# Summing each attention head's squares with one TensorE matmul over 128 rows, with GpSimd adding the row of denominators

## The chip, the core and the metric

The program runs on one core of a Trainium2 chip. Its time is the device time of one execution in microseconds, before against after the change, each as the median of several runs; three runs of the kernel before gave 2710.17 to 2711.34 us. The core has TensorE (PE in the rows), VectorE (DVE), ScalarE (ACT), GpSimd (POOL) and a queue on SyncE (SP) that issues the transfers. They run side by side and wait for each other by semaphores.

## The reference

Two layers of an encoder over 1024 tokens of width 1024. What matters here is the end of the attention: each of 8 heads gives an output of 64 values per token, and each head's output is normalized by itself before the next projection.

```
o = lax.map(one_block, (qn, qr))                       # softmax(q k) v, per head
attn = o.transpose(1, 0, 2, 3, 4).reshape(b, s, h * V_HEAD_DIM)
mix = concat([group_rms_norm(attn, g_attn_out[i], N_HEADS),   # y * rsqrt(mean(y*y) + EPS) * g, per head
              group_rms_norm(conv, g_conv_out[i], CONV_GROUPS)])
x = x + rms_norm(mix @ w_out[i], g_post_mix[i])
```

## The kernel before, in words

Every product runs with its operands split in a high and a low part (fp32r), and three matmuls of 128x512 (high x high, low x high, high x low; lines L1136 to L1138) give one product. The attention stage of a layer goes through 8 heads; a head has 8 blocks of 128 queries. For a block, TensorE makes the scores, VectorE their minima (`least`, L2387), ScalarE the exponentials (`exp`, L1866, with the sum of each row as its accumulator), TensorE turns the result over (`turn`, L1345), ScalarE copies the high part (`high`, L1654, tile `pth`), VectorE takes the low part (`low`, L2394, tile `ptl`), and TensorE multiplies with the values (`pv`, L1369 and L1370).

A head's output is not divided by the softmax denominator. With the exponential's sum D of a token, the norm of o/D needs sum(o*o) + 64*EPS*D*D, so that D*D takes the place of the constant in the root. For each head and each half `t` of the tokens, 32 times in a run, this chain follows:

- `out`: ScalarE copies half of the sum (tile `of`), `sum`: VectorE adds the other half (L2408).
- `square`: ScalarE squares it into 64 rows of `sq` (L1896). The other 64 rows hold the denominators' term, the same row 64 times over. It comes from GpSimd (D*D, L2683), VectorE (`den`, L2402 and L2404), four small stores to memory and one load that spreads the row over 64 partitions (L1075).
- `sq_high`: ScalarE copies the high part of all 128 rows, `sq_low`: VectorE takes the low part. In heads 0 to 6 they go to a slot of `wh` and `wl`, in head 7 to `yh` and `yl`.
- `var`: two matmuls on TensorE, one with the high and one with the low part (L1175, L1176), sum the 64 squares and one row of the denominators.
- `ln` and `r`: ScalarE takes the logarithm (L1913) and the exponential of minus half of it (L1917). `scale`: VectorE multiplies (L2419). `y`: ScalarE copies the high part (`yh` or `hh`), VectorE the low part. SyncE stores them to memory.

The order of the steps on TensorE, ScalarE and VectorE is written out by hand in three tables, `ATT_PE`, `ATT_ACT` and `ATT_DVE`, which each head runs through once. In `high.0.6.1` the first number is the head counted from the current one (0 this one, -1 the one before, 1 the next) and the others are block and half. A step for a head that does not exist is left out, so head 7 has no steps of a next head (no `kv`, `k`, `v`, `q`). Steps called `last` run in head 7 only: they split a unit of the next stage's weights (ScalarE the high part, VectorE the low part, 128x1024). After head 7 the tables run once more with only the -1 steps left, and then the projection of the mix follows, with `var` of the last head and half between its products. In both layers the tables are the same.

Of the kernel before, what the change touches and what calls it, by code (L numbers as in the profile page):

```python
# [218 lines left out]
turn.0.4.1 score.0.7 pv.0.1.0 pv.0.1.1 turn.0.5.0 turn.0.5.1 mix.0.0 q.1.1 turn.0.6.0 turn.0.6.1 mix.0.1  # L219
score.1.0 pv.0.2.0 turn.0.7.0 turn.0.7.1 mix.1.0 var.0.0 pv.0.2.1 score.1.1  # L220
""")

ATT_ACT = steps("""
high.0.0.0 high.0.0.1 exp.0.1 y.-1.0 v.1.0 k.1.0 last.7.1 exp.0.2 high.0.1.0 high.0.1.1 exp.0.3 v.1.1 k.1.1
out.-1.1 high.0.2.0 high.0.2.1 square.-1.1 sq_high.-1.1 unit.0 last.6.0 high.0.3.0 high.0.3.1 exp.0.4 ln.-1.1
last.7.2 exp.0.5 v_turned.1 high.0.4.0 high.0.4.1 r.-1.1 q.1.0 exp.0.6 y.-1.1 high.0.5.0 high.0.5.1 exp.0.7
out.0.0 high.0.6.0 high.0.6.1 square.0.0 last.7.3 sq_high.0.0 q.1.1 high.0.7.0 high.0.7.1 exp.1.0 ln.0.0 r.0.0
""")

ATT_DVE = steps("""  # L230
scale.-1.0 low.0.0.0 low.0.0.1 least.0.2 k.1.0 last.7.1 least.0.3 low.0.1.0 low.0.1.1 y.-1.0 k.1.1 sum.-1.1
low.0.2.0 low.0.2.1 sq_low.-1.1 least.0.4 low.0.3.0 low.0.3.1 den.0.0 least.0.5 unit.0 last.6.0 last.7.2
v_turned.1 least.0.6 q.1.0 low.0.4.0 low.0.4.1 scale.-1.1 least.0.7 q_low.1.0 low.0.5.0 low.0.5.1 q.1.1
sum.0.0 low.0.6.0 low.0.6.1 den.0.1 last.7.3 sq_low.0.0 least.1.0 q_low.1.1 low.0.7.0 low.0.7.1 y.-1.1
least.1.1
""")
# [231 lines left out]
def encoder(nc, x_in, w_units, w_head, p_in, gains, table, consts, out):  # L468
# [8 lines left out]
    def sem(name):  # L477
        return ctx.enter_context(nc.semaphore(name))
# [7 lines left out]
    with ctx:  # L486
# [386 lines left out]

        def square_parts(h):

            return (wh[:, 1, 0:4, :], wl[:, 1, 0:4, :]) if h < HEADS - 1 else (yh[:, :], yl[:, :])

# [54 lines left out]
        def _(sp):  # L932
# [82 lines left out]
            for L in range(DEPTH):  # L1015
# [53 lines left out]
                def load_sums(h, t):  # L1069

                    O = (L * HEADS + h) * 2 + t
                    sp.wait_ge(den_out, 64 * O + 64)
                    if O:
                        sp.wait_ge(o_ln, O)
                    sp.dma_start(sq[rows(1 - h % 2), 0, :], sums[O:O + 1].partition_broadcast(V_DIM)).then_inc(den_in, 16)  # L1075

# [56 lines left out]
        def _(pe):  # L1133
# [82 lines left out]
            for L in range(DEPTH):  # L1216
# [430 lines left out]
        def _(act):  # L1647
# [115 lines left out]
            for L in range(DEPTH):  # L1763
# [128 lines left out]
                def output_squares(h, a, t):  # L1892

                    O = (L * HEADS + h) * 2 + t
                    act.wait_ge(o_sum, O + 1)
                    nc.scalar.activation(sq[rows(a), 0, :], of[rows(a), :], ACT.Square).then_inc(o_sq, 1)  # L1896

                def high_of_squares(h, t):
                    O = (L * HEADS + h) * 2 + t
                    act.wait_ge(o_sq, O + 1)  # L1900
                    act.wait_ge(den_in, 16 * O + 16)
                    if (h, t) == (0, 0):
                        act.wait_ge(in_out, (L + 1) * len(IN_OUTS))
# [239 lines left out]
        def _(dve):  # L2143
# [98 lines left out]
            for L in range(DEPTH):  # L2242
# [386 lines left out]
        def _(pool):  # L2629
# [14 lines left out]
            for L in range(DEPTH):  # L2644
# [164 lines left out]
```

## Time and profile before

| what | before |
|---|---|
| time, median of 3 runs | 2710.78 us (2710.17 to 2711.34) |
| the profiled execution's own time | 2710.23 us |
| its span in the profile | 2708.4 us |
| TensorE busy in the span | 2693.3 us, 99% |
| VectorE, ScalarE, GpSimd busy | 2042.0, 1402.3, 302.2 us |
| attention stage of layer 0, about 225 to 495 us | TensorE 268.0, VectorE 235.1, ScalarE 224.9, GpSimd 5.5 us of 270 |

The profile is one execution; times in rows are microseconds from the span's start, durations in us or ns as marked. TensorE's matmuls overlap, so that a matmul that is listed with 0.39 us may start 0.23 us after the one ahead of it. The granted clock is 1.0 in all stages.

### The profile page before, as it was taken

Reading aid. Unit: us, or ns where it says so; the run is one execution under the profiler, and the core shown is the slowest. Engines: PE = TensorE matmul, PEld = TensorE weight load, DVE = VectorE, ACT = ScalarE, POOL = GpSimd, SP = SyncE. Lnnn points to the kernel's source line nnn. Section 1 sums busy time; section 2 is a strip of 40 time slices with the busy share of each in tenths; the row PEclk is TensorE's granted clock in tenths of the full one; section 3 lists DMA queues with packets and bytes.
Section 4 is the critical chain, followed back from the end, with each engine's and each line's share of the span. In section 5 each row is a group of like instructions: output and inputs, shape, how many; then the busy total and the mean of one; then the engine's idle time right before and its main releaser. Section 6 shows DMA issues by size and latency. Waiting matters only on the chain.

```text
span 2708.4 us, 34693 instructions
## 1 busy us (share of the span) xinstructions
PE 2693.3 (99%) x12854; PEld 2242.7 (83%) x12854; DVE 2042.0 (75%) x2767; ACT 1402.3 (52%) x2410; POOL 302.2 (11%) x329
## 2 busy tenths in 40 slices
PE   9999999999999999999999999999999999999999
PEld 7888888888888888888888888888888888888886
DVE  5468888476787777798866788893867787777986
ACT  5337888564333333356644478884633333333464
POOL 0230000001112111110003200000011111111000
PEclk9999999999999999999999999999999999999999
DMA  4211112531111111133232111133311111111422
GB/s 166 78 69 40 34 34 72 185 109 70 63 48 55 39 58 52 63 117 117 86 119 73 60 41 34 29 134 129 140 46 48 63 47 55 39 56 54 148 94 78
DMA packets 85943, 206.19 MB, mean 76 GB/s; under 512 B 8976, under 2 KB 37776, under 8 KB 84752
## 3 DMA queue, kind: packets, MB, share of 16 engines
q1 hardware_dynamic: 85776, 203.97, 22.4%
q8 instruction: 103, 1.69, 0.2%
q14 instruction: 64, 0.52, 0.1%
HBM read 172.42 MB, written 31.52 MB: 75 GB/s over the span
## 4 chain that ended last, share of the span: by engine, by line
PE 93%; DVE 4%; ACT 1%; issue 1%; DMA 0%; SPq 0%; DVEq 0%; ACTq 0%
PE ps L1136 28%; PE ps L1138 28%; PE ps L1137 27%; PE ps L1345 4%; PE ps L1370 2%; PE ps L1369 2%; DVE nm L2387 1%; DVE wl L2148 1%; PE ps L1175 1%; PE ps L1176 1%; DVE xf L2202 0%; DVE ptl L2394 0%; PE ps L1310 0%; DVE hl L2184 0%; DVE tmp L2178 0%
## 5 line engine op out<-in xcount | busy, mean ns | idle before, releaser
L1136 PE MATMUL ps<-hh,wh 128*128 128x512 f32 x2160 | 845.1, 391 | 2.3 <-DVE hl L2184 2.2
L1138 PE MATMUL ps<-hh,wl 128*128 128x512 f32 x2160 | 840.6, 389 | 0.0
L1137 PE MATMUL ps<-hl,wh 128*128 128x512 f32 x2160 | 840.5, 389 | 0.0
L1654 ACT ACTIVATE wh<-raw 128x256 fp32r<-128x256 f32 (+2 forms) x510 | 319.2, 631 | 437.7 <-PE ps L1138 310.0
L2148 DVE TENSOR_TENSOR wl<-raw,wh 128x256 fp32r<-128x256 f32 (+2 forms) x510 | 380.1, 758 | 148.7 <-ACT wh L1654 148.4
L1136 PEld LDWEIGHTS ps<-hh,wh 128*128 128x128 f32 x2160 | 405.6, 188 | 88.3 <-DVE wl L2148 3.1
L1137 PEld LDWEIGHTS ps<-hl,wh 128*128 128x128 f32 x2160 | 405.6, 188 | 85.4 <-issue 1.9
L1138 PEld LDWEIGHTS ps<-hh,wl 128*128 128x128 f32 x2160 | 405.5, 188 | 84.3
L2575 DVE TENSOR_TENSOR xf<-xf,ps 128x1024 f32<-128x1024 f32 x280 | 337.7, 1216 | 35.3 <-PE ps L1138 33.8
L1136 PE MATMUL ps<-hx,wh 128*128 128x512 f32 x448 | 174.4, 389 | 0.5 <-DVE xf L2575 0.5
L1137 PE MATMUL ps<-hx,wh 128*128 128x512 f32 x448 | 174.3, 389 | 0.0
L1138 PE MATMUL ps<-hx,wl 128*128 128x512 f32 x448 | 174.3, 389 | 0.0
L2394 DVE TENSOR_TENSOR ptl<-ps,pth 128x512 fp32r<-128x512 f32 x256 | 164.0, 681 | 8.4 <-ACT pth L1654 7.6
L1654 ACT ACTIVATE pth<-ps 128x512 fp32r<-128x512 f32 x256 | 140.1, 594 | 47.4 <-PE ps L1345 45.2
L2387 DVE TENSOR_REDUCE nm<-ps 128x1 f32<-128x1024 f32 x128 | 155.5, 1215 | 1.4 <-PE ps L1138 1.1
L1866 ACT ACTIVATE pr<-ps,nm 128x1024 f32<-128x1024 f32 x128 | 142.7, 1115 | 14.8 <-DVE nm L2387 13.1
L2701 POOL TENSOR_TENSOR spare<-raw 128x256 f32<-128x256 f32 x56 | 42.8, 764 | 871.9 <-DMA raw<-w_units 871.9
L1345 PE MATMUL ps<-cst,pr 128*128 128x128 f32 x1024 | 137.9, 274 | 1.1 <-DVE ptl L2394 1.1
L1345 PEld LDWEIGHTS ps<-cst,pr 128*128 128x128 f32 x1024 | 116.3, 140 | 14.5 <-issue 2.8
L1369 PE MATMUL ps<-pth,vv 128*128 128x256 f32 x512 | 128.1, 284 | 0.0
L1370 PE MATMUL ps<-ptl,vv 128*128 128x256 f32 x512 | 127.2, 283 | 0.0
L1691 ACT ACTIVATE sq<-xf 128x512 f32<-128x512 f32 x168 | 103.1, 623 | 46.4 <-DVE accy L2178 21.0
(241 smaller groups left out, 4310.8 us busy)
## 6 DMA issues: line engine op xcount, KB each, us to landing
raw<-w_units SPq DMA_DIRECT2D x170, 512.0 KB, 3.4
raw<-w_units SPq DMA_DIRECT2D x112, 256.0 KB, 2.9
x_mid<-xf SPq DMA_DIRECT2D x4, 2048.0 KB, 8.0
xf<-x_mid SPq DMA_DIRECT2D x4, 2048.0 KB, 7.8
hh<-mix_hi SPq DMA_DIRECT2D x14, 512.0 KB, 6.3
hl<-mix_lo SPq DMA_DIRECT2D x14, 512.0 KB, 7.4
stage<-w_head SPq DMA_DIRECT2D x16, 320.0 KB, 3.3
mix_hi<-cyh SPq DMA_DIRECT2D x8, 512.0 KB, 2.6
```

The lines of the kernel that those rows point to most:

```text
L1136: nc.tensor.matmul(dst, ah, bh, start=start, stop=False)
L1137: nc.tensor.matmul(dst, ah, bl, start=False, stop=False)
L1138: return nc.tensor.matmul(dst, al, bh, start=False, stop=stop)
L1345: last = nc.tensor.transpose(ps[:, 4 + b, c * P:(c + 1) * P], pr[:, s % 2, (4 * b + c) * P:(4 * b + c + 1) * P], ident)
L1369: nc.tensor.matmul(dst, vv[:, a, c, V_DIM:3 * V_DIM], pth[:, G % 2, c, :], start=c == 0, stop=False)
L1370: last = nc.tensor.matmul(dst, vv[:, a, c, 0:2 * V_DIM], ptl[:, G % 2, c, :], start=False, stop=c == 7)
L1654: return nc.scalar.activation(dst, src, ACT.Copy, **more)
L1866: nc.scalar.activation(pr[:, s % 2, :], ps[:, 2 * (s % 2):2 * (s % 2) + 2, :].rearrange("p b n -> p (b n)"), ACT.Exp, bias=nm[:, s % 2:s % ...
L2148: return V.tensor_tensor(dst, whole, high.bitcast(f32), ALU.subtract)
L2387: V.tensor_reduce(nm[:, s % 2:s % 2 + 1], ps[:, 2 * (s % 2):2 * (s % 2) + 2, :].rearrange("p b n -> p (b n)"), AX.X, ALU.min).then_inc(s_l ...
L2394: V.tensor_tensor(ptl[at], ps[:, 4 + b, :].rearrange("p (c q) -> p c q", c=4), pth[at].bitcast(f32), ALU.subtract).then_inc(t_lo, 1)
L2575: V.tensor_tensor(f, f, ps[:, bank:bank + 2, :], ALU.add if sign > 0 else ALU.subtract).then_inc(down_add, 1)
```

## The change

The squares now go to the 64 rows of `sq` where the denominators were. The load brings the denominators' row once, to one partition of the tile's second half (`sq[..., 1, :]`), and GpSimd adds it to one row of the squares (1x512, a new semaphore `den_add`). `sq_high` copies 64 rows, and `sq_low` writes the low part to the other 64 rows of the same tile. One matmul with a stationary matrix of ones then sums high and low part in one go. The load for t = 0 now waits for the `scale` of the head before (`o_y`), that for t = 1 for the add of t = 0, where both waited for `ln` before.

The three tables are also put in another order: `var` of t = 0 moves behind the next head's first scores; on ScalarE `ln` and `r` of t = 0 move into the next head, `y` behind `v` and `k`, and both `sq_high` some steps back; on VectorE `den` of t = 1 moves ahead, and `sq_low`, `scale`, `y` of t = 1 and a `q_low` move back.

```diff
 ATT_PE
-score.1.0 pv.0.2.0 turn.0.7.0 turn.0.7.1 mix.1.0 var.0.0 pv.0.2.1 score.1.1
+score.1.0 pv.0.2.0 turn.0.7.0 turn.0.7.1 mix.1.0 pv.0.2.1 score.1.1 var.0.0
 ATT_ACT (first row)
-high.0.0.0 high.0.0.1 exp.0.1 y.-1.0 v.1.0 k.1.0 last.7.1 exp.0.2 high.0.1.0 high.0.1.1 exp.0.3 v.1.1 k.1.1
+high.0.0.0 ln.-1.0 high.0.0.1 exp.0.1 r.-1.0 v.1.0 k.1.0 y.-1.0 last.7.1 exp.0.2 high.0.1.0 high.0.1.1 exp.0.3 v.1.1 k.1.1
 ATT_DVE (first row)
-scale.-1.0 low.0.0.0 low.0.0.1 least.0.2 k.1.0 last.7.1 least.0.3 low.0.1.0 low.0.1.1 y.-1.0 k.1.1 sum.-1.1
+low.0.0.0 low.0.0.1 least.0.2 scale.-1.0 k.1.0 last.7.1 least.0.3 low.0.1.0 low.0.1.1 y.-1.0 k.1.1 sum.-1.1
...
-                    sp.dma_start(sq[rows(1 - h % 2), 0, :], sums[O:O + 1].partition_broadcast(V_DIM)).then_inc(den_in, 16)
+                    if t:
+                        sp.wait_ge(den_add, O)
+                    elif O:
+                        sp.wait_ge(o_y, O)
+                    sp.dma_start(sum_row(h, 1), sums[O:O + 1]).then_inc(den_in, 16)
...
-                    two_passes(ps[:, 6 + t, :], ones_r[:, 2 + a, :], *square_parts(h)).then_inc(o_var, 1)
+                    parts = half_of(wh, 1)[:, 0, :] if h < HEADS - 1 else yh[:, :]
+                    nc.tensor.matmul(ps[:, 6 + t, :], ones_r[:, 0, :], parts, start=True, stop=True).then_inc(o_var, 1)
...
-                    nc.scalar.activation(sq[rows(a), 0, :], of[rows(a), :], ACT.Square).then_inc(o_sq, 1)
+                    nc.scalar.activation(sq[rows(1 - a), 0, :], of[rows(a), :], ACT.Square).then_inc(o_sq, 1)
...
-                    act.wait_ge(den_in, 16 * O + 16)
+                    act.wait_ge(den_add, O + 1)
-                    copy(square_parts(h)[0], sq[:, 0, :]).then_inc(o_sq_hi, 1)
+                    copy(square_part(h, 0), sq[rows(1 - h % 2), 0, :]).then_inc(o_sq_hi, 1)
...
+                def add_sums(h, t):
+                    O = (L * HEADS + h) * 2 + t
+                    pool.wait_ge(den_in, 16 * O + 16)
+                    pool.wait_ge(o_sq, O + 1)
+                    pool.wait_ge(den_sq, min(O + 2, (L + 1) * HEADS * 2))
+                    nc.gpsimd.tensor_tensor(sum_row(h, 0), sum_row(h, 0), sum_row(h, 1), ALU.add).then_inc(den_add, 1)
```

The change adds lines, so a line's number is some 10 to 20 higher after it. On ScalarE, from the `sq_high` of head 6, t = 0, over the border into head 7 and up to that head's `last` unit (`wh<-raw`), the order before is this; `pth<-ps` are `high`, `pr,den` are `exp`, and `hh<-of` is `y`:

```order
L1654 ACTIVATE wh<-sq 128x512 [waits den_in,o_sq]
L1654 ACTIVATE hh<-xacc 128x512 [waits q_f]
L1654 ACTIVATE pth<-ps 128x4x128 [waits t_out] x2
L1866 ACTIVATE pr,den<-ps,nm 128x1024 [waits den_sq,t_out,s_least]
L1913 ACTIVATE sq<-ps 64x512 [waits o_y,o_var]
L1917 ACTIVATE sq<-sq 64x512 [waits o_ln]
L1654 ACTIVATE pth<-ps 128x4x128 [waits pv_out,t_out]
L1654 ACTIVATE pth<-ps 128x4x128 [waits t_out]
L1866 ACTIVATE pr,den<-ps,nm 128x1024 [waits t_out,s_least]
L1654 ACTIVATE hh<-of 64x512 [waits o_y]
L1654 ACTIVATE wh<-raw 128x1024 [waits in_out,w_in1]
L1866 ACTIVATE pr,den<-ps,nm 128x1024 [waits t_out,s_least]
```

and with the change:

```order
L1664 ACTIVATE hh<-xacc 128x512 [waits q_f]
L1664 ACTIVATE wh<-sq 64x512 [waits den_add,o_sq]
L1664 ACTIVATE pth<-ps 128x4x128 [waits t_out] x2
L1876 ACTIVATE pr,den<-ps,nm 128x1024 [waits den_sq,t_out,s_least]
L1664 ACTIVATE pth<-ps 128x4x128 [waits pv_out,t_out]
L1923 ACTIVATE sq<-ps 64x512 [waits o_y,o_var]
L1664 ACTIVATE pth<-ps 128x4x128 [waits t_out]
L1876 ACTIVATE pr,den<-ps,nm 128x1024 [waits t_out,s_least]
L1927 ACTIVATE sq<-sq 64x512 [waits o_ln]
L1664 ACTIVATE hh<-of 64x512 [waits o_y]
L1664 ACTIVATE wh<-raw 128x1024 [waits in_out,w_in1]
L1876 ACTIVATE pr,den<-ps,nm 128x1024 [waits t_out,s_least]
```

The copy of squares now waits for GpSimd and stands right in front of two `high` copies, the logarithm and the root follow in the next head, and `y` stands, as before, ahead of the weight unit.

On VectorE at the same place, from the minimum of head 7's block 1 on, the order before is this (`of<-of,gv,sq` is `scale`, `wl<-raw,wh` the unit's low part):

```order
L2387 TENSOR_REDUCE nm<-ps 128x1 [waits s_out]
L2419 SCALAR_TENSOR_TENSOR of<-of,gv,sq 64x512 [waits o_r]
L2394 TENSOR_TENSOR ptl<-ps,pth 128x4x128 [waits t_hi] x2
L2387 TENSOR_REDUCE nm<-ps 128x1 [waits s_out]
L2148 TENSOR_TENSOR wl<-raw,wh 128x1024 [waits w_hi]
L2387 TENSOR_REDUCE nm<-ps 128x1 [waits s_out]
L2394 TENSOR_TENSOR ptl<-ps,pth 128x4x128 [waits t_hi] x2
```

and with the change:

```order
L2397 TENSOR_REDUCE nm<-ps 128x1 [waits s_out]
L2158 TENSOR_TENSOR yl<-of,yh 64x512 [waits o_hi]
L2158 TENSOR_TENSOR hl<-xacc,hh 128x512 [waits q_hi]
L2404 TENSOR_TENSOR ptl<-ps,pth 128x4x128 [waits t_hi] x2
L2397 TENSOR_REDUCE nm<-ps 128x1 [waits s_out]
L2428 SCALAR_TENSOR_TENSOR of<-of,gv,sq 64x512 [waits o_r]
L2158 TENSOR_TENSOR wl<-raw,wh 128x1024 [waits w_hi]
L2397 TENSOR_REDUCE nm<-ps 128x1 [waits s_out]
L2404 TENSOR_TENSOR ptl<-ps,pth 128x4x128 [waits t_hi] x2
```

`scale` has moved behind the minimum of block 2, and two splits have come in ahead of block 0's `low`.

On TensorE at the end of the attention, `var` of head 7, t = 0, stands before in front of the value products of the blocks 4 and 5 (eight matmuls):

```order
L1138 MATMUL ps<-hh,wl 128x512
L1175 MATMUL ps<-yh,ones_r 128x512 [waits o_sq_lo]
L1176 MATMUL ps<-yl,ones_r 128x512
L1369 MATMUL ps<-pth,vv 128x256
L1370 MATMUL ps<-ptl,vv 128x256
```

and with the change behind them:

```order
L1378 MATMUL ps<-pth,vv 128x256
L1379 MATMUL ps<-ptl,vv 128x256
L1388 MATMUL ps<-yh,ones_r 128x512 [waits o_sq_lo]
L1378 MATMUL ps<-pth,vv 128x256 [waits t_lo]
L1379 MATMUL ps<-ptl,vv 128x256
```

It is one matmul where it was two, and it stands eight value matmuls later.

## Rows read from the trace of the kernel before

**Rows 1.** Busy us in layer 0's attention stage, granted clock, DMA share, GB/s:
```profile
225.00:495.00 270.00, 268.00 (x1699) 235.25 (x1699) 235.12 (x342) 224.92 (x401) 5.49 (x16) 1.00 0.20 65
```

**Rows 2.** What TensorE waited for, whole span: us in total, times, longest:
```profile
PE ps L1136 <- ACT pr L1866: 1.7, 4, 0.5
...
PE ps L1345 <- DVE ptl L2394: 1.1, 4, 0.4
```

**Rows 3.** The chain that ended last, 316 to 354 us: start, us, what:
```profile
320.45 0.23 PE ps L1175
```

**Rows 4.** Timeline of TensorE around the start of head 3: start, us, line:
```profile
320.20 0.47 PE L1175 MATMUL ps<-wh,ones_r 128*128 128x512 f32 x1
...
323.09 1.03 PE L1345 MATMUL ps<-cst,pr 128*128 128x128 f32 x8
...
339.02 0.39 PE L1176 MATMUL ps<-wl,ones_r 128*128 128x512 f32 x1
339.34 0.71 PE L1310 MATMUL ps<-cst,accy 64*128 64x64 f32 x8
```

**Rows 5.** Timeline of ScalarE around the start of head 3:
```profile
317.83 0.62 ACT L1896 ACTIVATE sq<-of 64x512 f32<-64x512 f32 x1
...
320.05 1.09 ACT L1654 ACTIVATE pth<-ps 128x512 fp32r<-128x512 f32 x2 [0.41 <-PE ps L1345]
...
322.02 0.21 ACT L1866 ACTIVATION_READ_ACCUMULATOR pr<-ps,nm 128x1 f32 x1
```

**Rows 6.** GpSimd's adds of 128x512 and squares of 128x4, ns min/median/max:
```profile
L2639 POOL TENSOR_TENSOR accy<-accy,sq x12: 1287/1293/1298, 84.0 to 1469.5; 128x512 f32<-128x512 f32 x12
...
L2683 POOL TENSOR_TENSOR den<-den x32: 198/200/539, 230.0 to 1825.7; 128x4 f32<-128x4 f32 x32
```

**Rows 7.** Timeline of GpSimd beside VectorE work on two SBUF tiles:
```profile
110.18 1.73 POOL L2661 TENSOR_TENSOR uu<-uu,rpre 128x512 f32<-128x512 f32 x1 [3.24 <-DVE uu L2307]
```

**Rows 8.** VectorE's adds of a PSUM tile, beside GpSimd's weight sums, ns:
```profile
L2575 DVE TENSOR_TENSOR xf<-xf,ps x280: 1205/1216/1222, 678.9 to 2535.3; 128x1024 f32<-128x1024 f32 x140
```

**Rows 9.** Timeline of ScalarE at the start of head 7, layer 0:
```profile
463.38 0.62 ACT L1654 ACTIVATE hh<-of 64x512 fp32r<-64x512 f32 x1
463.90 1.05 ACT L1654 ACTIVATE wh<-raw 128x1024 fp32r<-128x1024 f32 x1
465.39 1.12 ACT L1866 ACTIVATE pr<-ps,nm 128x1024 f32<-128x1024 f32 x1 [0.43 <-DVE nm L2387]
```

**Rows 10.** Timeline of VectorE at the start of head 7, layer 0:
```profile
462.28 0.74 DVE L2419 SCALAR_TENSOR_TENSOR of<-of,gv,sq 64x512 f32<-64x512 f32 x1
...
464.14 1.21 DVE L2387 TENSOR_REDUCE nm<-ps 128x1 f32<-128x1024 f32 x1
465.28 1.21 DVE L2148 TENSOR_TENSOR wl<-raw,wh 128x1024 fp32r<-128x1024 f32 x1
...
467.54 1.27 DVE L2394 TENSOR_TENSOR ptl<-ps,pth 128x512 fp32r<-128x512 f32 x2
```

**Rows 11.** Timeline of TensorE at the start of head 7, layer 0:
```profile
463.54 0.50 PE L1136 MATMUL ps<-kh,hh 128*128 128x512 f32 x1 [0.54 <-ACT pr L1866]
...
468.36 1.22 PE L1345 MATMUL ps<-cst,pr 128*128 128x128 f32 x8 [0.38 <-DVE ptl L2394]
```

**Rows 12.** Timeline of TensorE behind head 7's first `var`, and at its last:
```profile
490.64 0.28 PE L1369 MATMUL ps<-pth,vv 128*128 128x256 f32 x1
...
491.59 0.28 PE L1369 MATMUL ps<-pth,vv 128*128 128x256 f32 x1
...
498.98 0.39 PE L1175 MATMUL ps<-yh,ones_r 128*128 128x512 f32 x1
```

**Rows 13.** Timeline of ScalarE ahead of it:
```profile
490.84 0.59 ACT L1913 ACTIVATE sq<-ps 64x512 f32<-64x512 f32 x1 [1.19 <-PE ps L1176]
...
496.37 0.63 ACT L1654 ACTIVATE yh<-sq 128x512 fp32r<-128x512 f32 x1
```

**Rows 14.** Timeline of VectorE ahead of it:
```profile
497.03 0.69 DVE L2148 TENSOR_TENSOR yl<-sq,yh 128x512 fp32r<-128x512 f32 x1 [1.36 <-ACT yh L1654]
```

More of the change, by code:

```diff
@@ L219 @@
 turn.0.4.1 score.0.7 pv.0.1.0 pv.0.1.1 turn.0.5.0 turn.0.5.1 mix.0.0 q.1.1 turn.0.6.0 turn.0.6.1 mix.0.1
-score.1.0 pv.0.2.0 turn.0.7.0 turn.0.7.1 mix.1.0 var.0.0 pv.0.2.1 score.1.1
+score.1.0 pv.0.2.0 turn.0.7.0 turn.0.7.1 mix.1.0 pv.0.2.1 score.1.1 var.0.0
 """)
 ATT_ACT = steps("""
-high.0.0.0 high.0.0.1 exp.0.1 y.-1.0 v.1.0 k.1.0 last.7.1 exp.0.2 high.0.1.0 high.0.1.1 exp.0.3 v.1.1 k.1.1
-out.-1.1 high.0.2.0 high.0.2.1 square.-1.1 sq_high.-1.1 unit.0 last.6.0 high.0.3.0 high.0.3.1 exp.0.4 ln.-1.1
+high.0.0.0 ln.-1.0 high.0.0.1 exp.0.1 r.-1.0 v.1.0 k.1.0 y.-1.0 last.7.1 exp.0.2 high.0.1.0 high.0.1.1 exp.0.3 v.1.1 k.1.1
+out.-1.1 high.0.2.0 high.0.2.1 square.-1.1 unit.0 last.6.0 high.0.3.0 sq_high.-1.1 high.0.3.1 exp.0.4 ln.-1.1
 last.7.2 exp.0.5 v_turned.1 high.0.4.0 high.0.4.1 r.-1.1 q.1.0 exp.0.6 y.-1.1 high.0.5.0 high.0.5.1 exp.0.7
-out.0.0 high.0.6.0 high.0.6.1 square.0.0 last.7.3 sq_high.0.0 q.1.1 high.0.7.0 high.0.7.1 exp.1.0 ln.0.0 r.0.0
+out.0.0 high.0.6.0 high.0.6.1 square.0.0 last.7.3 q.1.1 sq_high.0.0 high.0.7.0 high.0.7.1 exp.1.0
 """)
 ATT_DVE = steps("""
-scale.-1.0 low.0.0.0 low.0.0.1 least.0.2 k.1.0 last.7.1 least.0.3 low.0.1.0 low.0.1.1 y.-1.0 k.1.1 sum.-1.1
-low.0.2.0 low.0.2.1 sq_low.-1.1 least.0.4 low.0.3.0 low.0.3.1 den.0.0 least.0.5 unit.0 last.6.0 last.7.2
+low.0.0.0 low.0.0.1 least.0.2 scale.-1.0 k.1.0 last.7.1 least.0.3 low.0.1.0 low.0.1.1 y.-1.0 k.1.1 sum.-1.1
+low.0.2.0 low.0.2.1 least.0.4 low.0.3.0 sq_low.-1.1 low.0.3.1 den.0.0 least.0.5 unit.0 last.6.0 last.7.2
 v_turned.1 least.0.6 q.1.0 low.0.4.0 low.0.4.1 scale.-1.1 least.0.7 q_low.1.0 low.0.5.0 low.0.5.1 q.1.1
-sum.0.0 low.0.6.0 low.0.6.1 den.0.1 last.7.3 sq_low.0.0 least.1.0 q_low.1.1 low.0.7.0 low.0.7.1 y.-1.1
-least.1.1
+sum.0.0 den.0.1 low.0.6.0 low.0.6.1 last.7.3 least.1.0 sq_low.0.0 low.0.7.0 low.0.7.1 least.1.1 y.-1.1
+q_low.1.1
 """)
@@ L685, in encoder @@
         den_in = sem("den_in")
+        den_add = sem("den_add")
         o_var = sem("o_var")
@@ L872, in low_at, with square_part, sum_row @@
             return yl[rows(a), :] if h < HEADS - 2 else hl[rows(a), PAIRS - 1, hs(t)]
-        def square_parts(h):
-            return (wh[:, 1, 0:4, :], wl[:, 1, 0:4, :]) if h < HEADS - 1 else (yh[:, :], yl[:, :])
+        def square_part(h, low):
+            part = rows(h % 2 if low else 1 - h % 2)
+            return half_of(wh, 1)[part, 0, :] if h < HEADS - 1 else yh[part, :]
+        def sum_row(h, i):
+            first = V_DIM * (1 - h % 2)
+            return sq[first:first + 1, i, :]
         def is_kr(w):
@@ L1072, in load_sums @@
                     sp.wait_ge(den_out, 64 * O + 64)
-                    if O:
-                        sp.wait_ge(o_ln, O)
-                    sp.dma_start(sq[rows(1 - h % 2), 0, :], sums[O:O + 1].partition_broadcast(V_DIM)).then_inc(den_in, 16)
+                    if t:
[3 more added lines that the diff above has]
+                    sp.dma_start(sum_row(h, 1), sums[O:O + 1]).then_inc(den_in, 16)
                 def load_mix(c, done):
@@ L2412, in low_of_squares @@
                     dve.wait_ge(o_sq_hi, (L * HEADS + h) * 2 + t + 1)
-                    high, rest = square_parts(h)
-                    low(rest, sq[:, 0, :], high).then_inc(o_sq_lo, 1)
+                    low(square_part(h, 1), sq[rows(1 - h % 2), 0, :], square_part(h, 0)).then_inc(o_sq_lo, 1)
                 def output(h, a, t, j):
@@ L2681, in _ @@
                             pool.wait_ge(den_turn, O - 1)
+                            pool.wait_ge(den_add, O - 1)
                         part = den[:, h % 2, 4 * t:4 * t + 4]
                         nc.gpsimd.tensor_tensor(den2[:, t, 0:4], part, part, ALU.mult).then_inc(den_sq, 1)
+                        if h or t:
+                            add_sums(*((h, 0) if t else (h - 1, 1)))
+                add_sums(HEADS - 1, 1)
+                pool.wait_ge(den_add, (L + 1) * HEADS * 2)
                 pool.wait_ge(x_new, post_at(L, 0) * 16 + 16)
```

## The prediction, made before the changed kernel ran

> **What bounds the kernel now.** I read the busy times by stage first. In layer 0's attention stage TensorE works 268.0 of 270 us at the full granted clock, with VectorE at 235 and ScalarE at 225 [rows 1]: TensorE sets the pace, the other two follow closely behind. Then the waits of TensorE: over the whole run it waited four times for the exponentials, 1.7 us in all, and four times for the low parts, 1.1 us [rows 2], two of each in a layer. So a matmul less is time less, as long as nothing that TensorE waits for comes later, and the margins of ScalarE and VectorE decide how much is kept. The chain gives the price of a matmul of `var`: 0.23 us [rows 3], not the 0.39 to 0.47 for which it is listed [rows 4], since matmuls overlap.
>
> **What is saved.** `var` is run 2 x 8 x 2 = 32 times and loses one matmul each time: 32 x 0.228 = 7.3 us, where nothing else waits. One small wait goes too. Behind the `var` of t = 1 the transposes of the next head's values start 339.34 - 339.02 = 0.32 us after the second matmul [rows 4], 0.09 more than the pitch: they wait for the low part of block 3, which stands on VectorE behind a squares' split that waits for ScalarE. With the new order that split is no longer ahead of the minimum. It is there in heads 1 to 6 of both layers, 12 x 0.09 = 1.1 us; the bounds are nothing and 1.1, I take 1.1.
>
> **What is added, and its cover inside the heads.** GpSimd's add of 1x512 isn't in the trace. Its nearest rows are adds of 128x512, 1.29 us in all twelve cases, and squares of 128x4, 0.20 us [rows 6]. The second number of the shape is the one that each lane works through, so I take 1.29; bounds 0.20 and, where it meets VectorE on the memory, the 1.73 us of a product of 128x512 [rows 7]. The Trainium skill, GPSIMD Engine Reference, section Elementwise — side-by-side cycle accounting, gives 4497 ns for an add with 2048 elements a row, a quarter of which would be 1.12 us, an estimate from that page. By it the sum below would be 0.7 us lower; the row of the same length decides.
>
> At a head's start the add is paid by ScalarE. Before, `square` ends at 317.83 + 0.62 = 318.45 and the `high` copies of block 7 start at 320.05, after 0.41 of waiting for TensorE; the exponential that TensorE turns next ends 2.18 after that, at 322.23 [rows 5], and TensorE needs it at 323.09 [rows 4]. After, all of it comes 0.23 earlier, since the `var` of t = 1 ahead of it is shorter. `square` ends at 318.22, the add at 319.6 with 0.1 for the handover, the copy of the high squares holds ScalarE for 0.52 (as the copy of that length in [rows 9]: 463.90 - 463.38), the `high` copies start at 320.15 and the exponential ends at 322.33. TensorE gets there 0.46 earlier than before, at 322.63. The margin is 0.3, and I price the add at nothing there; each 0.1 us above an add of some 1.55 would be 0.1 us at each head. `ln` comes behind one more `high` copy, where `kv` waits for it, with about 0.5 to spare by the same walk. At t = 1 I reckon with a margin of 0.2. The load now brings one row. It waits for `scale` of the head before, some 7 us ahead of its add, and the next load of head weights is queued behind it, whose unit is split most of a head later: nothing.
>
> **Head 7.** There is no `kv`, `k`, `v`, `q` of a next head here, so nothing lies between `scale`, `y` and the weight unit. Before, VectorE does `scale` at 462.28, early enough that ScalarE copies `y` at 463.38 and the unit at 463.90 without a wait, and its exponential of block 2 at 465.39 [rows 9, 10]. After, `scale` stands behind the minimum of block 2. That ends as before at about 464.14 + 1.21 - 0.2 = 465.15, since two splits of 0.6 have come in ahead of it, 0.67 of `scale` has gone and VectorE waits for ScalarE's later copies. So `scale` ends near 465.85, and now in series: `y` 0.52 (466.4), the unit's copy 1.05 (467.45), the unit's low part on VectorE 1.15 (468.65), the minimum of block 3 1.14 (469.8), the first `low` half of block 1 0.68, with handovers 470.6. TensorE waits for that `low` now already, and starts at 468.36 [rows 11]: 2.2 later. About 0.1 comes back where squares' work has left VectorE. Since the two matmuls saved there (0.46) are lost in the wait as well, the price against the 7.3 is 2.1 + 0.46 = 2.6 us in a layer. The bounds: nothing, and 3.2 if the minimum of block 2 is late too by the 0.6 of one split.
>
> **The end of the attention.** `var` of head 7, t = 0, moves behind eight value matmuls, 491.59 - 490.64 = 0.95 us [rows 12]; with a matmul less its `ln` comes 0.73 later than 490.84 [rows 13]. From there on the half t = 1 is a chain without slack (one tile `of` for both halves) down to `sq_low`, which ends at 497.03 + 0.69 = 497.72 [rows 14], 1.26 ahead of the last `var` at 498.98 [rows 12]. Into that chain comes the add: 1.29 + 0.1. So `sq_low` ends at 497.72 + 0.73 + 1.39 = 499.85, and TensorE is there at 498.75: a wait of 1.2 us in a layer (with an add of 0.20, 0.1; with one of 1.73, 1.6). VectorE is idle meanwhile, so nothing holds the add up. `y` of that half is needed some 5 us after `var` and keeps about its distance, as both move.
>
> **The sum.** -7.3 - 1.1 + 2 x 2.6 + 2 x 1.2 = -0.8 us on the profiled execution's own 2710.23 (its span is 2708.4), that is 2709.4. The median of the runs is 0.55 above that execution; I say 2709.7. The gain is taken nearly whole by the waits.
>
> **Rivals.**
> (1) Faster. The wait in head 7 doesn't come, because `scale` is done before ScalarE asks for it: the walk above has a step too many, as when the splits ahead of block 2's minimum fit into idle time. For it speaks that VectorE is idle an eighth of the stage [rows 1]; against it, that VectorE's rows follow without a gap just there [rows 10]. Without the 2 x 2.6 the time is 2704.5; without the waits at the end too, 2702.1.
> (2) Slower. The add takes longer than the margin at the heads' starts. From 1.55 us on it decides; at 1.73 [rows 7], 0.2 to 0.3 us at 28 adds are 7 us, and 0.8 at the two ends: 2717.5. The row with 1.73 is of GpSimd beside VectorE work that reads two SBUF tiles. Beside the adds stand `low` and minima, which read PSUM, and such adds on VectorE stay at 1205 to 1222 ns in all 280 cases though GpSimd works beside many of them [rows 8]. The Trainium skill, SBUF — State Buffer, section SBUF: two separate sides, says that the two engines share a port as a lock, taken by a VectorE instruction with two SBUF inputs or by GpSimd. That agrees with both rows.
> (3) No change in what the heads give: the removed matmuls are hidden under a wait that I took for filled, and head 7 and the end cost as above: 2710.2 + 2 x 3.8 = 2717.8 us at most. It needs TensorE idle in the heads, which it is not [rows 2].
>
> **How the numbers follow.** What a measurement tells from no change is about 0.2%, 5.4 us, so between 2705.4 and 2716.2. My forecast with its own range of 2706.5 to 2713 has 0.6, rival 1 has 0.2 (with the ends' waits kept it lies just outside the 0.2%), rival 2 0.15, rival 3 0.05. Of the last two I count half within the 0.2%, of rival 1 a fourth. Faster 0.17, same 0.69, slower 0.14. The range from 2703.5 to 2716.5 leaves out the far ends of rivals 1 and 2.
>
> **What would show it.** `var` as 32 single matmuls, the GpSimd add at about 1.3 us and an unbroken TensorE in heads 1 to 6, each some 0.5 us shorter; in head 7 a wait of about 2.5 us for a `low` part, ScalarE's `y` waiting for `scale`; at the end a wait of about 1.2 us of the last `var` for the squares' low part, in both layers. I am wrong if the add is above 1.55 us, if waits for exponentials show at the start of every head, or if head 7 shows none.

## The result, and the profile after

The changed kernel takes 2718.57 us, median of 7 runs (2717.45 to 2719.88), the kernel before beside it 2710.78: 1.0029 times as long, 95% interval 1.002 to 1.0039. It is slower by 7.8 us, where no change to speak of was forecast (2709.7 us). The profiled execution of after took 2719.73 us against 2710.23, so 9.5 us have to be found.

The first places to look are the attention stages by windows (us of busy time for TensorE, its weight loads, VectorE, ScalarE, GpSimd; granted clock; DMA share; GB/s), layer 0 and layer 1 of the changed kernel, against [rows 1]:

```profile
225.00:495.00 270.00, 264.77 (x1661) 229.97 (x1659) 235.61 (x338) 223.73 (x397) 23.77 (x31) 0.99 0.17 55
1570.00:1845.00 275.00, 269.91 (x1689) 234.10 (x1688) 238.91 (x342) 226.86 (x404) 23.79 (x31) 0.99 0.18 56
```

TensorE has some 3 us of idle time more, and the granted clock is no longer 1.00. What TensorE waited for over the whole span (us, times, longest), where [rows 2] had 1.7 and 1.1:

```profile
PE ps L1354 <- DVE ptl L2404: 4.8, 4, 2.2
PE ps L1145 <- ACT pr L1876: 1.8, 2, 0.9
...
PE ps L1388 <- DVE yh L2158: 1.6, 2, 0.8
...
PE ps L1354 <- ACT pr L1876: 0.8, 3, 0.4
```

Two of these are the forecast waits: 2.2 us for a low part (head 7) and 0.8 for the squares' low part (the end), in each layer. In head 7 the chain is the one that was walked through. VectorE in the changed kernel, against [rows 10]:

```profile
464.12 1.22 DVE L2397 TENSOR_REDUCE nm<-ps 128x1 f32<-128x1024 f32 x1
465.25 0.73 DVE L2428 SCALAR_TENSOR_TENSOR of<-of,gv,sq 64x512 f32<-64x512 f32 x1
467.63 1.22 DVE L2158 TENSOR_TENSOR wl<-raw,wh 128x1024 fp32r<-128x1024 f32 x1 [1.65 <-ACT wh L1664]
...
469.91 1.28 DVE L2404 TENSOR_TENSOR ptl<-ps,pth 128x512 fp32r<-128x512 f32 x2
```

`scale` ends at 465.98 (forecast 465.85), and TensorE turns at 470.74 (forecast 470.6):

```profile
470.74 1.23 PE L1354 MATMUL ps<-cst,pr 128*128 128x128 f32 x8 [2.24 <-DVE ptl L2404]
```

What the forecast did not have stands right behind it. TensorE alone by windows of 2 us, and by one that lies inside the fall (busy us, count, granted clock, DMA share, GB/s):

```profile
468.00:470.00 2.00, 0.49 (x5) 1.00 0.92 342
470.00:472.00 2.00, 1.26 (x9) 1.00 0.93 348
472.00:474.00 2.00, 2.00 (x7) 0.57 1.04 418
474.00:476.00 2.00, 2.00 (x13) 0.58 1.02 418
476.00:478.00 2.00, 2.00 (x14) 1.00 1.03 420
...
472.30:475.60 3.30, 3.30 (x13) 0.50 1.02 412
```

Behind 2.24 us of idle time the clock falls to its lower level, 1.2 GHz (0.50 in the last window), which loses (1 - 0.57) x 2 + (1 - 0.58) x 2 = 1.7 us in clocks, and comes back. In the profiled execution this happens in both layers.

And what the forecast counted on is not there. The time from the square of head 0 to that of head 6 (t = 0, layer 0) is 455.50 - 249.10 = 206.40 us after and 455.33 - 249.13 = 206.20 before; six heads were to be 3.3 us shorter. The table splits the attention stage of every kernel of this study by such rows: the mean of a head over heads 0 to 5 of both layers (from ScalarE's `square` of head 0, t = 0, to that of head 6, a sixth of it), and the tail (from head 6's `square`, t = 0, to the start of the last `var`), in each layer. The times are medians of a kernel's runs, heads and tails are read from its one profiled execution.

| kernel | us | a head, us | tails, us |
|---|---|---|---|
| before | 2710.78 | 34.40 | 43.65, 43.67 |
| after | 2718.57 | 34.39 | 48.16, 48.19 |
| e1: after, no wait for the add | 2715.25 | 34.26 | 47.17, 45.61 |
| e2: after in the old order | 2752.29 | 37.26 | 47.19, 47.15 |
| e3: old order, no wait for the add | 2717.30 | 34.76 | 44.67, 44.68 |
| e4: before in the new order | 2724.09 | 34.89 | 47.48, 47.56 |
| e5: old order, no wait, add of one element | 2707.12 | 34.04 | 43.80, 43.82 |
| e6: after, exponential first | 2715.03 | 34.41 | 45.39, 45.40 |
| e7: e6 with `ln` first | 2712.56 | 34.20 | 45.38, 45.38 |
| e8: after, unit later | 2715.94 | 34.38 | 46.04, 46.01 |
| e9: e7 with both ends mended | 2710.80 | 34.20 | 44.40, 44.40 |
| e10: after, `ln` first alone | 2719.20 | 34.39 | 48.15, 46.97 |
| e11: e7, no wait, add of one element | 2706.88 | 33.97 | 44.31, 44.29 |

By it the tails cost 2 x 4.5 = 9.0 of the 9.5 us, and the heads give nothing.

How a head loses its saving is easy to miss, since the list of waits shows almost nothing there: it only counts a gap behind a matmul's modelled end. The pitch shows it. TensorE in head 2 of the changed kernel:

```profile
300.62 0.28 PE L1379 MATMUL ps<-ptl,vv 128*128 128x256 f32 x1
300.95 1.23 PE L1354 MATMUL ps<-cst,pr 128*128 128x128 f32 x8
```

A matmul of this shape is followed after 0.12 us; here 0.33 go by, with no wait listed. The turn needs the low part that VectorE makes in 300.11 + 0.69 = 300.80, the first of these two:

```profile
300.11 1.29 DVE L2404 TENSOR_TENSOR ptl<-ps,pth 128x512 fp32r<-128x512 f32 x2
```

And that stands on a ScalarE that has had no gap since the copy of `y`. ScalarE in the same head:

```profile
283.27 0.63 ACT L1906 ACTIVATE sq<-of 64x512 f32<-64x512 f32 x1
...
285.41 0.63 ACT L1664 ACTIVATE wh<-sq 64x512 fp32r<-64x512 f32 x1 [0.85 <-POOL sq L2692]
...
293.69 0.63 ACT L1664 ACTIVATE yh<-of 64x512 fp32r<-64x512 f32 x1 [0.15 <-DVE of L2428]
294.35 1.12 ACT L1876 ACTIVATE pr<-ps,nm 128x1024 f32<-128x1024 f32 x1
...
300.33 0.63 ACT L1906 ACTIVATE sq<-of 64x512 f32<-64x512 f32 x1
```

From the square of t = 0 to that of t = 1 it takes 17.06 us, and 17.03 to 17.22 in heads 1 to 5 of both layers; before it was 16.34 to 16.97 there. The other place of the loss is a head's start, where the first turn waits for the exponential. At head 3 it is longest and listed; the other odd heads are like head 5, with 0.50 us from `var` to the turn instead of 0.23 and nothing listed; the even ones lose nothing there:

```profile
322.35 0.39 PE L1388 MATMUL ps<-wh,ones_r 128*128 128x512 f32 x1
323.17 1.09 PE L1354 MATMUL ps<-cst,pr 128*128 128x128 f32 x8 [0.43 <-ACT pr L1876]
...
391.29 0.39 PE L1388 MATMUL ps<-wh,ones_r 128*128 128x512 f32 x1
391.79 1.09 PE L1354 MATMUL ps<-cst,pr 128*128 128x128 f32 x8
```

The add itself is as forecast: 32 times, 1.28 us in the mean (group of the page: busy us, mean ns, GpSimd's idle time ahead):

```profile
L2692 POOL TENSOR_TENSOR sq<-sq 1x512 f32<-1x512 f32 x32 | 40.9, 1278 | 96.2 <-ACT sq L1906 78.5 <-issue 17.7
```

### The profile page after: what moved, and what is told of

It is laid out like the page before. It is cut to its first block and busy times, and to the rows that moved or that the text cites. A ratio compares the mean times of both kernels' runs of the same rounds, so it can differ in the third digit from the quotient of the medians.

```text
span 2717.9 us, 34695 instructions
## 1 busy us (share of the span) xinstructions
PE 2695.0 (99%) x12822; PEld 2238.2 (82%) x12822; DVE 2047.9 (75%) x2767; ACT 1407.4 (52%) x2410; POOL 343.1 (13%) x361
```

## The experiments

**Four kernels to part the add from the order.** Theory A: ScalarE's wait for the add takes the heads' saving. Theory B: the new order does. Theory C: there was none to be had.

e1, the add's result unused and not waited for by the copy of the squares:

```diff
-act.wait_ge(den_add, O + 1)
+if O: act.wait_ge(den_add, O)
-tensor_tensor(sum_row(h, 0), sum_row(h, 0), sum_row(h, 1), ALU.add)
+tensor_tensor(sum_row(h, 1), sum_row(h, 1), sum_row(h, 1), ALU.add)
```

(`ln` waits for this add instead, and each load of a row for the add before it, so that the tile stays ordered.)

> The changed kernel in its new order, but ScalarE's copy of the high squares no longer waits for GpSimd's add: the add works on the loaded row alone, at its full length, and its result is not used (the denominators' row is left out of the variance). Theory A (in the heads the saved matmuls are lost because ScalarE stands for some 1.5 us from the square's end to the copy, at every half of a head, which makes the exponentials late): the heads' period falls from 34.43 us by 0.4 to 0.5, 12 to 14 times, and the wait at the attention's end (0.8 us a layer) goes; the wait in head 7 and the low clock behind it stay: 2710 us (2708 to 2712). Theory B (it is the new order of ScalarE and VectorE, with `y` behind `scale` ahead of the exponential of block 2): the period stays at 34.4, only the end's wait goes: 2717. Theory C (the removed matmul was hidden under something else that neither touches): period 34.4, 2717 as well.

2715.25 us, ratio to before 1.0018 (1.0009 to 1.0028). Heads became 0.13 us shorter, not 0.4 to 0.5. Theory A alone falls: the wait is about a quarter of the heads' loss. The run shows one thing more. In layer 0 and layer 1 TensorE waits the same 2.58 us in head 7:

```profile
470.93 1.23 PE L1354 MATMUL ps<-cst,pr 128*128 128x128 f32 x8 [2.58 <-DVE ptl L2406]
479.66 0.66 PE L1354 MATMUL ps<-cst,pr 128*128 128x128 f32 x4 [0.18 <-ACT pr L1876]
...
1814.78 1.23 PE L1354 MATMUL ps<-cst,pr 128*128 128x128 f32 x8 [2.58 <-DVE ptl L2406]
1821.98 0.66 PE L1354 MATMUL ps<-cst,pr 128*128 128x128 f32 x4 [0.18 <-ACT pr L1876]
```

and the clock, by windows of 16 us around it, fell behind the first wait only:

```profile
464.00:480.00 16.00, 13.24 (x78) 0.89 0.98 367
1808.00:1824.00 16.00, 13.24 (x87) 1.00 0.95 359
```

The same work takes 479.66 - 470.93 = 8.73 us in one layer and 1821.98 - 1814.78 = 7.20 in the other: 1.53 us is the price of the low clock, with nothing else changed (the tails say 47.17 - 45.61 = 1.56).

e4, the kernel before with the three tables of the changed kernel:

```diff
 before.py
-ATT_PE, ATT_ACT, ATT_DVE of before
+ATT_PE, ATT_ACT, ATT_DVE of after
```

> The arithmetic of the kernel before (two matmuls, no add) in the new order. Theory A: heads as before (34.41 us), since there is no add to wait for; the order alone brings the wait in head 7 (2.2 us and what the clock takes behind it, 1.7): 2710.8 + 2 x 3.7, 2716 to 2719 us. Theory B: the order also makes each head longer, by the 0.4 to 0.5 us that it takes from the saved matmuls in the changed kernel: 2722 to 2725.

2724.09 us, 1.0048 (1.0033 to 1.0063), heads of 34.89: theory B. With two matmuls the order alone makes a head 0.49 us longer, and the matmuls saved in the changed kernel (34.89 - 34.39 = 0.50 a head) only pay that back.

e2 and e3, the changed arithmetic in the old order, with ScalarE's wait for the add and without it (the edits of e1):

```diff
 after.py (e2), e1 (e3)
-ATT_PE, ATT_ACT, ATT_DVE of after
+ATT_PE, ATT_ACT, ATT_DVE of before
```

> The changed arithmetic (one matmul, GpSimd's add) in the order of the kernel before on TensorE, ScalarE and VectorE. Here ScalarE meets the copy of the high squares straight behind the square and stands the full 1.5 us, with no other copy in between. Theory A: no wait in head 7 and no low clock behind it, but at 14 heads' starts and at t = 1 the exponentials come some 1.1 us later than before against a margin of 0.3 to 0.5, so heads get longer by 0.3 to 1 us in spite of the matmul saved: 2716 to 2727 us. Theory B: heads are shorter by 0.46 and head 7 does not wait: 2703 to 2706.

> The changed arithmetic in the order of the kernel before, and without ScalarE's wait for the add (as in the kernel of the first of these runs; the denominators' row is left out of the variance). Theories A and B both say that now all 32 matmuls are saved and nothing is given back: 2702 to 2704 us, a period of 33.9 in the heads. Theory C (saved matmuls are hidden in the heads whatever else is done): period 34.4 as before, 2709 to 2711.

e2 took 2752.29 us, far above the range of theory A. In the old order ScalarE stands the full wait,

```profile
286.20 0.63 ACT L1906 ACTIVATE sq<-of 64x512 f32<-64x512 f32 x1
288.33 0.63 ACT L1664 ACTIVATE wh<-sq 64x512 fp32r<-64x512 f32 x1 [1.49 <-POOL sq L2692]
```

and a head is 2.9 us longer, although it has two matmuls less; in three of the heads the clock fell as well, behind waits of TensorE of 1.54, 1.54 and 1.60 us. So the add did need another order. e3 missed what all theories said: 2717.30 us, heads of 34.76, although ScalarE's copy does not wait for the add. The reason stands in VectorE's rows. Its small product of 128x32 (ns min/median/max), always 181 to 184 before and after, is

```profile
L2416 DVE TENSOR_SCALAR dent<-dent x32: 181/183/781, 236.0 to 1835.6; 128x32 f32<-128x32 f32 x32
```

here (15 of the 32 are slow; in e2 15 as well, up to 1.03 us), and the slow ones end when GpSimd's add ends (VectorE, then GpSimd, at the start of head 2 and half a head later):

```profile
285.14 0.20 DVE L2414 STREAM_TRANSPOSE dent<-den 128x32 f32<-128x32 f32 x1
285.38 0.50 DVE L2416 TENSOR_SCALAR dent<-dent 128x32 f32<-128x32 f32 x1
...
302.23 1.02 DVE L2160 TENSOR_TENSOR wh<-sq,wh 64x512 fp32r<-64x512 f32 x1 [0.25 <-ACT wh L1664]
```
```profile
284.80 1.03 POOL L2694 TENSOR_TENSOR sq<-sq 1x512 f32<-1x512 f32 x1 [2.36 <-ACT sq L1906]
...
301.67 1.03 POOL L2694 TENSOR_TENSOR sq<-sq 1x512 f32<-1x512 f32 x1 [2.87 <-ACT sq L1906]
```

The first product ends at 285.88 against GpSimd's 285.83, the split at 303.25, 0.55 behind GpSimd's 302.70, where it takes 0.69 alone. Neither ends before GpSimd is done. That is the rule of the Trainium skill, SBUF — State Buffer, section SBUF: two separate sides (a lock on a shared port, held for a whole instruction); this trace agrees with it for these two kinds of work, the small product and the split of two SBUF tiles (15 of its 28 cases took 1.02 to 1.38 us). It does not hold for all work in SBUF: the transpose ahead of the product runs in the middle of the add and takes its usual 0.20 us, and the low part of a turned block, which reads PSUM, takes 0.67 to 0.68 us in 27 cases beside an add, as elsewhere. In the changed kernel the new order keeps such work clear of the adds nearly everywhere: `dent` takes 181 to 183 ns and the split of squares 684 to 689 there, and only one split of a weight unit in head 7 of each layer meets an add (1.38 us instead of 1.22).

**The floor.** e5 is e3 with an add of one element:

```diff
-tensor_tensor(sum_row(h, 1), sum_row(h, 1), sum_row(h, 1), ALU.add)
+one = sum_row(h, 1)[:, 0:1]
+tensor_tensor(one, one, one, ALU.add)
```

> The floor: one matmul, the order of the kernel before, ScalarE does not wait for the add, and the add works on one element instead of 512 (some 0.2 us; the denominators' row is left out of the variance). In the run with the full add beside this order VectorE's small product took 0.50 us instead of 0.18 and a split of squares 1.02 instead of 0.69, each until GpSimd's add had ended. Theory D (that collision is why that run had heads of 34.7 us): without it heads take 33.9 to 34.0 us and the kernel 2702 to 2705. Theory C (VectorE and ScalarE have no room for a shorter TensorE in the heads at all): heads stay at 34.3 to 34.4, 2709 to 2711 us.

2707.12 us, 0.9986 (0.9977 to 0.9995). Theory D is right that the collision made e3's heads long (34.76 to 34.04), and `dent` takes 0.18 again. But the time is higher than it said. With the add all but gone, a head saves 0.36 us of the 0.46 that two matmuls take, and the kernel 3.4 us of 7.3. What is missing in the heads stands at the values' transposes: they start 0.33 to 0.68 us behind `var` in heads 1 to 6, 0.45 in the mean, where it was 0.32 to 0.33 before, and wait for VectorE's low part of block 3. So this is the floor of the old order only; e11 below comes to 33.97 us in another.

**What it is in the order.** Three changes of the changed kernel's tables.

e6: the exponential of block 2 ahead of `y` on ScalarE, and head 7's weight unit later:

```diff
 ATT_ACT
-v.1.0 k.1.0 y.-1.0 last.7.1 exp.0.2 high.0.1.0 high.0.1.1 exp.0.3 v.1.1
+v.1.0 k.1.0 exp.0.2 y.-1.0 high.0.1.0 high.0.1.1 exp.0.3 last.7.1 v.1.1
 ATT_DVE
-k.1.0 last.7.1 least.0.3 low.0.1.0 low.0.1.1 y.-1.0 k.1.1
+k.1.0 least.0.3 low.0.1.0 low.0.1.1 y.-1.0 last.7.1 k.1.1
```

> The changed kernel, with the exponential of block 2 on ScalarE ahead of the copy of `y` of the half before, and head 7's weight unit later on both engines (ScalarE behind the exponential of block 3, VectorE behind the low part of `y`). Theory B: what the new order costs stands in the row scale, `y`, exponential of block 2: in head 7 the exponential starts at 465.4 instead of 467.5 and TensorE does not wait; the clock does not fall behind it, 2 x (2.2 + 1.6) = 7.6 us less, and heads 0.1 to 0.2 shorter: 2708 to 2711 us. Rival: heads stay at 34.4 since ScalarE's work between the exponential and the third turn is the same in sum, so only head 7 changes: 2711 to 2712. Rival: the clock falls anyway: 2714.

2715.03 us, 1.0016 (1.0007 to 1.0025). Head 7 is as expected: the long wait is gone (the longest for a low part is 0.7 us, one of 0.9 for an exponential stays), the clock stays at 2.4 GHz throughout the attention, and the tails lose 2.8 us each. The heads stay at 34.41, as the first rival said. The total lies above all three cases: head 7 keeps a wait of 0.68 us one block later, behind the unit's low part in its new place, and the median of the changed kernel, from which I reckoned, holds only part of the clock's price (its profiled execution took 1.2 us more).

e7: e6, and `ln` first:

```diff
-high.0.0.0 ln.-1.0 high.0.0.1
+ln.-1.0 high.0.0.0 high.0.0.1
```

> As the run with the exponential first, and the logarithm of t = 0 ahead of both copies of the next head's first turned block, into the 0.75 us in which ScalarE stood for TensorE in the changed kernel. If ScalarE's work in the first half of a head is what holds it (17.06 us in every head), 0.3 to 0.5 us come back in each of 12 to 14 heads against the run before: 2703 to 2706 us. If VectorE is what holds it (no gap for 12 us from a head's start), nothing changes: within 1 us of the run before. If `ln` waits for `var`, the copies come 0.1 later: 1 to 2 us more.

2712.56 us, 1.0006 (0.9998 to 1.0015): 2.5 us less than e6, heads of 34.20. That is 0.21 us a head, less than the 0.3 to 0.5 of the first case and more than the second allows, so ScalarE's work holds a head only in part.

e10: the same line alone, in the changed kernel:

> The changed kernel with nothing but the logarithm of t = 0 put ahead of both copies of the next head's first turned block on ScalarE. If the place of `ln` alone takes 0.2 us of each head (as between the two runs that had the exponential first), heads take 34.2 instead of 34.4 us and the kernel 2715 to 2716. If it only counts once the exponential of block 2 is no longer behind `y`, heads stay at 34.4: 2718 to 2719. Head 7's wait and the low clock stay.

2719.20 us, 1.0031 (1.002 to 1.0043), heads of 34.39: the second case. Why `ln` alone gives nothing, ScalarE in head 2 of e10 and of e7 shows:

```profile
283.77 0.63 ACT L1906 ACTIVATE sq<-of 64x512 f32<-64x512 f32 x1
...
294.19 0.63 ACT L1664 ACTIVATE yh<-of 64x512 fp32r<-64x512 f32 x1 [0.61 <-DVE of L2428]
294.85 1.12 ACT L1876 ACTIVATE pr<-ps,nm 128x1024 f32<-128x1024 f32 x1
```
```profile
284.11 0.63 ACT L1906 ACTIVATE sq<-of 64x512 f32<-64x512 f32 x1
...
293.98 1.12 ACT L1876 ACTIVATE pr<-ps,nm 128x1024 f32<-128x1024 f32 x1
...
295.21 0.63 ACT L1664 ACTIVATE yh<-of 64x512 fp32r<-64x512 f32 x1
```

In e10 ScalarE is done 0.46 us earlier and stands 0.61 instead of 0.15 for `scale`, which VectorE does behind the minimum of block 2; the exponential behind `y` starts 11.08 us from the square, as in the changed kernel (294.35 - 283.27). In e7 it starts after 9.87, `y` finds `scale` done, and the square of t = 1 comes after 16.77 instead of 17.06. In e6 the exponential came after 10.27, but the square of t = 1 only after 17.19. So the two moves count together: `y` out of the exponential's way, and `ln` in the 0.74 us in which ScalarE stood for TensorE anyway.

e8: only the weight unit later, `y` where the change put it:

```diff
-y.-1.0 last.7.1 exp.0.2 high.0.1.0 high.0.1.1 exp.0.3 v.1.1
+y.-1.0 exp.0.2 high.0.1.0 high.0.1.1 exp.0.3 last.7.1 v.1.1
```

(VectorE's table as in e6.)

> The changed kernel with one thing moved: head 7's weight unit, behind the exponential of block 3 on ScalarE and behind the low part of `y` on VectorE; `y` stays ahead of the exponential of block 2. By the row of splits in head 7 the exponential starts at 466.65 instead of 467.51 and the second minimum comes 1.2 earlier: TensorE's wait for the low part falls from 2.2 to 0.6 or 0.9. If the clock stays full then, 2 x (1.5 + 1.6) less: 2712 us; if it falls as before, 2715.5. Nothing changes in heads 0 to 6.

2715.94 us, 1.002 (1.0011 to 1.0029). TensorE's wait falls to 0.62, and the clock stays at 1.00 from 464 to 480 us; but the next turn now waits too, for the low part behind the moved unit:

```profile
469.66 1.23 PE L1354 MATMUL ps<-cst,pr 128*128 128x128 f32 x8 [0.62 <-DVE ptl L2404]
473.91 1.22 PE L1354 MATMUL ps<-cst,pr 128*128 128x128 f32 x8 [0.68 <-DVE ptl L2404]
```

A tail falls by 2.15 us, where 3.1 were expected for a full clock: 1.62 of the wait and 1.5 of the clock back, less 0.68 and what TensorE's next waits take.

**What is left of the add, and the best version.** e11 is e7 with the edits of e1 and e5.

> As the run with `ln` first, but without ScalarE's wait for the add and with an add of one element (the denominators' row is left out of the variance). It prices what is left of the add in that order. If the rest of 0.18 us a head against the floor (34.0) is ScalarE's wait for the add: heads of 34.0, no wait at the end, 2712.6 - 2.5 - 2 = 2707 to 2709 us. If it is the order: heads stay at 34.2, 2710 to 2711.

2706.88 us, 0.9986 (0.9977 to 0.9995), a little below the range. Heads of 33.97, so the remaining 0.23 us a head (34.20 - 33.97) is the add's, its wait and its length together, which this run does not part. 0.43 of the 0.46 us of two matmuls arrive here.

e9 is e7 with head 7's end mended (`endvar` is `var` of head 7, which is left out at its later place):

```diff
 ATT_PE
-mix.1.0 pv.0.2.1 score.1.1 var.0.0
+mix.1.0 endvar.0.0 pv.0.2.1 score.1.1 var.0.0
 low_of_squares
+if (h, t) == (HEADS - 1, 1):
+    dve.wait_ge(den_in, 16 * O + 16)
+    dve.wait_ge(o_sq, O + 1)
+    V.tensor_tensor(sum_row(h, 0), sum_row(h, 0), sum_row(h, 1), ALU.add).then_inc(den_add, 1)
 GpSimd
-add_sums(HEADS - 1, 1)
```

> As the run with `ln` first, with head 7's end mended: `var` of head 7, t = 0, ahead of the last eight value matmuls of that half again, and the denominators' row of head 7, t = 1, added by VectorE (idle there) instead of GpSimd. By the rows of the run before, `sq_low` of t = 0 ends just as TensorE comes to the new place of `var`, so the half t = 1 starts 0.9 us earlier, the add is 0.6 shorter, and the last `var`'s wait of 0.8 goes: 1.4 to 1.8 us in a layer, 2709 to 2710 us. Rival: TensorE waits at the earlier `var` instead, 0.3 to 0.9 us: 2710.5 to 2711.5.

2710.80 us, 1.0 (0.9991 to 1.0009): the best version found of the changed arithmetic that adds the whole row, and no faster than the kernel before. The last `var` doesn't wait any more; the tails are 1.0 us shorter than in e7, not 1.4 to 1.8. By the starts the wait had cost 500.73 - 499.55 - 0.23 = 0.95 us in e7, and TensorE has no wait at the earlier `var`, so there was no more to get back.

## Why the prediction was wrong

The sum was -0.8 us on the profiled execution, and +9.5 came. By its steps:

**The price of a matmul, and 32 of them (-7.3 us).** The pitch of 0.23 us [rows 3] holds, and in heads 0 to 5 nothing of it arrived: 34.39 us a head against 34.40. With the 0.09 for the values' transposes 0.55 a head was counted, 6.6 us in twelve heads. This is the step that failed: that such a matmul is saved where nothing that TensorE waits for comes later, and that nothing does in the heads. The words "I price the add at nothing there" were one part of it, and the other part was not priced at all: the moved `ln`, `scale` and `y` were walked through for head 7 only, on the ground that in the other heads `kv`, `k`, `v` and `q` lie between. They lie between on TensorE's side; on ScalarE `y` stood right ahead of the exponential of block 2 in every head. e7 gives back 0.19 us a head by mending the order, e11 another 0.23 by taking the add away, 0.42 of the 0.46 together. How much is whose depends on what is taken away first: in the order of the change the wait for the add is worth 0.13 (e1), and the order alone costs 0.49 with two matmuls (e4). With both out of the way the price of a matmul was nearly right (0.43 in e11, and 0.36 in the old order, e5).

**The small wait of the values' transposes (-1.1 us).** It was no wait. In heads 1 to 6 of layer 0 before, the low part that they need had ended 0.2 to 0.7 us ahead of them, and they start 0.32 to 0.33 behind the second matmul in all six; that is what such a change of shape takes. After, it is 0.33 to 0.49: the order has put `sq_low` between the two low parts of block 3, and in three of the six heads the second is now awaited.

**The add.** 1.28 us against 1.29 [rows 6], with 0.13 ahead of it and 0.09 behind: 1.50 from the square's end to the copy, where 1.39 was reckoned. The forecast had the exponential done 4.11 us behind the square's end and TensorE there at 4.41. In the changed kernel TensorE is there at 4.26 and the exponential, with the read of its sum, is done at 4.20 in the even heads, which just pass, but at 4.49 in the odd ones, which wait 0.26 to 0.30 us (head 3 of layer 0 waits 0.59): 1.9 us in twelve heads. The mechanism of rival 2 acts, then, though the add stays below the 1.55 us from which it was to decide: the margin of 0.3 was not there.

**Head 7 (+2.6 us in a layer).** Right, to 0.14 us in time and place. Missing was what a wait of this length does to the clock: in the profiled execution it fell in both layers, 1.5 us each by e1. Behind the same wait it sometimes does not fall (e1, e10), which fits the 2.4 us over which the runs of the changed kernel spread.

**The end (+1.2 us in a layer).** The wait is there, listed with 0.81 us; by the starts it costs 1.0:

```profile
502.46 0.39 PE L1147 MATMUL ps<-hh,wl 128*128 128x512 f32 x1
503.65 0.50 PE L1388 MATMUL ps<-yh,ones_r 128*128 128x512 f32 x1 [0.81 <-DVE yh L2158]
```

503.65 - 502.46 = 1.19, where the pitch is 0.23. 1.2 were forecast. The forecast for a tail comes out at -3 x 0.23 + 2.6 + 1.2 = +3.1 us; it measured +4.5, nearly all of the difference the clock's 1.5.

Heads 6.5 and tails 2.8 (clock 3.0): 9.3 of the 10.3 us between forecast and measurement. The other 1.0 lies outside the two stretches of the table, most of it between the last `var` of layer 0 and the first `square` of layer 1 (1091.43 us after, 1090.83 before), and its cause stays open.

**Small sums.** Two do not come out as written, and neither decides anything: with an add of 1.12 us the sum is 2 x (1.29 - 1.12) = 0.3 us lower, not 0.7, since the add enters it once in a layer; and 2710.23 - 0.8 + 0.55 is 2710.0, not 2709.7.

**The rivals.** The number of rival 3 (2717.8 us) came nearest. It asked for a TensorE that is idle in the heads before, which is not what the runs show; the saving was there in part, and was taken by the order and the add. Rival 2 gave 2717.5, hardly further off; its waits are there, but in the odd heads only. Rival 1 is refuted by head 7's wait.

## What to carry to other kernels

Where the engines behind the pacing one have little idle time (13% and 17% here), price a moved step in the stretch where it lands, on the engine that it lands on, in every pass of the loop and not only where it looks exposed; an engine that is busy for 83% of a stage (ScalarE here) can be full for eight microseconds in it. When a saving is missing and the list of waits is empty, compare the pitches of the pacing engine row by row: waits shorter than a matmul's tail are listed nowhere. And count a long wait of TensorE (1.54 to 2.74 us here) with the clock that may fall behind it, 1.5 us more.

## What the runs showed of the hardware

- TensorE's clock fell to 1.2 GHz behind a wait of 2.24 us (after, both layers), of 2.38 us (e4, both layers), of 2.58 us (e1, layer 0), of 2.74 us (e10, layer 0), and of 1.54, 1.54 and 1.60 us (e2). It did not fall behind waits as long: 2.58 us in layer 1 of e1, 2.72 in layer 1 of e10, 1.75 and 1.76 in e2. In the attention stages of the other runs the longest wait was 0.5 to 1.1 us, and the clock never fell. So the length of a wait alone does not tell whether it falls. A fall cost 1.53 us (e1).
- A GpSimd add of 1x512 takes as long as one of 128x512 (1.28 and 1.29 us); with one row as both inputs it takes 1.03 (e3).
- Some VectorE work stands still while GpSimd adds in SBUF (e3): a product of 128x32 from SBUF to SBUF takes 0.50 instead of 0.18 us (0.78 at most), a split of two SBUF tiles 1.02 (1.38 at most) instead of 0.69. A transpose of 128x32 from SBUF to SBUF (0.19 to 0.20 us in all 32 cases) and splits of a PSUM tile (0.67 to 0.68) are not held by the same adds.
